# Sums of squares on GpSimd, unread extra products and turned stick-breaking values in a four-layer transformer kernel

### What is the reference?

```python
def rms_norm(x, w):
    xf = x.astype(jnp.float32)
    y = xf * lax.rsqrt(jnp.mean(xf * xf, axis=-1, keepdims=True) + RMS_EPS)
    return (y * w.astype(jnp.float32)).astype(x.dtype)

def swiglu(h, w_in, w_out):
    gate, up = jnp.split(h @ w_in, 2, axis=-1)
    return (jax.nn.silu(gate) * up) @ w_out

# one layer: mixer, then feed-forward, each as
#   h = rms_norm(x, norm_w[...]) * (1.0 + scale) + shift
#   x = x + gate * rms_norm(part(h), norm_w[...])

def stick_breaking_attention(q, k, v):   # half of the second layer's mixer, one block of queries
    z = jnp.einsum('bqhd,bkhd->bhqk', qb, k).astype(jnp.float32) * scale
    strict = kpos[None, :] < tq[:, None]
    log_1m = jnp.where(strict, jax.nn.log_sigmoid(-z), 0.0)
    after = lax.cumsum(log_1m, axis=3, reverse=True) - log_1m
    w = jnp.where(strict, jnp.exp(jax.nn.log_sigmoid(z) + after), 0.0)
    o = jnp.einsum('bhqk,bkhd->bqhd', w.astype(dt), v)
```

### Which lines change?

- For the four norms in front of the feed-forward parts, GpSimd squares the chunks of X and adds them up (`x_squares`), and TensorE makes one product with ones, behind the first two gate/up tiles; ScalarE's eight squares and seven of TensorE's products go. GpSimd's weight transfers (`side`) are issued around that. One weight split of ScalarE's comes earlier (before the wait of the first gate).
- TensorE gets products that nobody reads (`spare`): nine before each feed-forward part; three before, one between and six behind the sums of each mixer after the first; three in the first mixer's compressed branch; and, in the attention steps, one wherever the projections woven in have run out (`filled`).
- In stick-breaking the values are the stationary operand, so that the result stands turned in banks 1 and 3; ScalarE and VectorE split it from there. Two copies and four of the eight chunk transposes of that mixer go.

```diff
+            def spare(b, n):
+                claim(b)
+                q.wait_ge(s_con, 16)
+                for _ in range(n):
+                    mm(banks[b][:, 0:S], ones, cosT)
+
+            def filled(fill, b):
+                yield from fill
+                while True:
+                    spare(b, 1)
+                    yield
...
@@ ffn (TensorE)
                     for b, h, l in two:
                         for c in range(2):
                             step(b, h, l, c, kc)
-                    stat_add(2 * s, kc)
+                claim(6)
+                rel[6] = [(s_ln, 2 * s + 1)]
+                q.wait_ge(s_xs, KC * (f + 1))
+                mm(banks[6][:, 0:S], ones, SUMQ[:, :]).then_inc(s_st, 1)
...
@@ compress, compressed (TensorE)
                             if l == 7:
+                                if x == 0:
+                                    spare(3, 1)
                                 yield
...
                         t.then_inc(s_csc, 1)
                         yield
+                        spare(3, 1)
                         yield
...
-                weave(attend(ab_steps(), 0), f)
+                weave(attend(ab_steps(), 0), filled(f, 2))
...
-                weave(attend(cd_steps(), 1), f)
+                weave(attend(cd_steps(), 1), filled(f, 2))
...
@@ fourth (TensorE, stick-breaking)
-                    mm(banks[1][:, hs], w[:, 0:128], v[0])
-                    mm(banks[3][:, hs], w[:, 128:256], v[0], stop=False)
-                    mm(banks[3][:, hs], w[:, 256:384], v[1], start=False).then_inc(s_sv, 1)
-                    rel[1], rel[3] = [(s_ob, 1)], [(s_ob, 2)]
+                    if h % 4 == 0:
+                        claim(b)
+                        rel[b] = [(s_ol, 8 + 7 + h // 4)]
+                    mm(banks[b][r:r + 64, c0:c0 + 256], v[0], w[:, 0:256], stop=False)
+                    mm(banks[b][r:r + 64, c0 + 128:c0 + 256], v[1], w[:, 256:384], start=False).then_inc(s_sv, 1)
...
-                weave(stick(), twice(f))
+                weave(stick(), twice(filled(f, 2)))
                 drain(f)
-                drain(transposed(1))
-                out_proj(s, 1)
+                drain(transposed(1, range(4), (4, 5, 6, 2)))
+                out_proj(s, 1, (0, 1, 2, 3) + tuple(4 + c for c in STICK_OUT))
...
-                weave_before(attend(hy_steps(m), m), f)
+                weave_before(attend(hy_steps(m), m), filled(f, 2))
...
@@ tensor, the loop over s
                 if s and s % 2 == 0:
+                    spare(2, 3)
                     for c in range(KC):
                         stat_add(2 * s, c)
+                        spare(2, 1 if c < KC - 1 else 6)
+                elif s:
+                    spare(4, 9)
...
@@ scaled_h, ffn (ScalarE)
-                    square(2 * s, c, X[:, c, :])
...
                     next_tile()
+                    if j == 0:
+                        split_high(at.tile + AHEAD - 1)
...
@@ mixer_cd (VectorE; ScalarE copies each chunk's high part likewise)
-                for qt in range(2):
-                    q.wait_ge(s_sv, 8)
-                    e.tensor_copy(O[:, qt, 512:1024], banks[1 + 2 * qt][:, :]).then_inc(s_ob, 1)
-                drain(transposed(1))
+                drain(transposed(1, range(4), (4, 5, 6, 2)))
+                for n, c in enumerate(STICK_OUT):
+                    q.wait_ge(s_oh, 8 + 4 + n + 1)
+                    tt(HL[:, 4 + c, :], stick_out(c), HH[:, 4 + c, :].bitcast(F), ALU.subtract).then_inc(s_ol, 1)
...
@@ gpsimd
+            def x_squares(s):
+                f = s // 2
+                q.wait_ge(s_st, ST0[2 * s])
+                for c in range(KC):
+                    q.wait_ge(s_x, 8 * (s - 1) + c + 1)
+                    x = X[:, c, :]
+                    if c == 0:
+                        e.tensor_tensor(SUMQ[:, :], x, x, ALU.mult).then_inc(s_xs, 1)
+                        continue
+                    q.wait_ge(s_xs, KC * f + c)
+                    e.tensor_tensor(SQ[0][:, :], x, x, ALU.mult).then_inc(s_xq, 1)
+                    q.wait_ge(s_xq, (KC - 1) * f + c)
+                    e.tensor_tensor(SUMQ[:, :], SUMQ[:, :], SQ[0][:, :], ALU.add).then_inc(s_xs, 1)
+
+            at = Bag()
+            at.side = 0
+            for s in range(1, 8, 2):
+                side(side_done[s - 1] + MRING)
+                x_squares(s)
+            side(len(SIDE))
```

More of the change, by code:

```diff
@@ L153, in width, with stat_counts @@
     return TW
+def stat_counts():
+    squares, sums = [0], [0]
+    for which in range(16):
+        odd_x = which % 4 == 2
+        squares.append(squares[-1] + (0 if odd_x else KC))
+        sums.append(sums[-1] + (2 if which % 2 else 1 if odd_x else KC))
+    return squares, sums
+SQ0, ST0 = stat_counts()
 class On:
@@ L185 @@
 STEP0 = [0, 24, 32, 40]
+STICK_OUT = (0, 2, 1, 3)
 def numbers(tiles):
@@ L359, in build @@
         s_mask = sem("tri_mask")
+        s_xs = sem("x_squares_summed")
+        s_xq = sem("x_square")
         s_pool = sem("pool_own")
@@ L518, in o_ready, with stick_out @@
                 return ((s_oa, 2), (s_on, 8), (s_oa, 4), (s_oa, 6))[m]
-            return ((s_on, 6), (s_ob, 2), (s_ob, 4), (s_ob, 6))[m]
+            return ((s_on, 6), None, (s_ob, 2), (s_ob, 4))[m]
+        def stick_out(c):
+            return banks[(1, 3)[c // 2]][:, 256 * (c % 2):256 * (c % 2) + 256]
         def drain(*gens):
@@ L571, in stat_add @@
                 q.wait_ge(s_con, 16)
-                q.wait_ge(s_sq, 8 * which + c + 1)
+                q.wait_ge(s_sq, SQ0[which] + c + 1)
                 mm(banks[6][:, 0:S], ones, SQ[c % 2][:, :], start=(c == 0), stop=(c == KC - 1)).then_inc(s_st, 1)
@@ L580, in stat_sum @@
                 mm(banks[6][:, 0:S], ones, SUMQ[:, :], stop=False).then_inc(s_st, 1)
-                q.wait_ge(s_sq, 8 * which + 8)
+                q.wait_ge(s_sq, SQ0[which] + 8)
                 mm(banks[6][:, 0:S], ones, SQ[1][:, :], start=False).then_inc(s_st, 1)
@@ L892, in fourth @@
                     v = [cd.VD[:, kt, 64 * h:64 * h + 64] for kt in range(2)]
-                    hs = slice(64 * h, 64 * h + 64)
+                    r, b, c0 = 64 * (h % 2), (1, 3)[h // 4], 256 * (h // 2 % 2)
                     q.wait_ge(s_zw, h + 1)
                     q.wait_ge(s_take, TAKEN[1, "M", 1 if h < 4 else 2, 1])
-                    if h == 0:
-                        claim(1)
-                        claim(3)
-                    mm(banks[1][:, hs], w[:, 0:128], v[0])
-                    mm(banks[3][:, hs], w[:, 128:256], v[0], stop=False)
-                    mm(banks[3][:, hs], w[:, 256:384], v[1], start=False).then_inc(s_sv, 1)
-                    rel[1], rel[3] = [(s_ob, 1)], [(s_ob, 2)]
+                    if h % 4 == 0:
[3 more added lines that the diff above has]
+                    mm(banks[b][r:r + 64, c0 + 128:c0 + 256], v[1], w[:, 256:384], start=False).then_inc(s_sv, 1)
                 def stick():
@@ L1047, in square @@
             def square(which, c, src):
-                n = 8 * which + c
-                if which % 2 == 0:
-                    q.wait_ge(s_st, 5 * which + c - 1)
+                if which % 2 == 0 and c >= 2:
+                    q.wait_ge(s_st, ST0[which] + c - 1)
                 elif c < 2:
-                    q.wait_ge(s_st, 5 * which + 3)
+                    q.wait_ge(s_st, ST0[which])
                 else:
@@ L1057, in rstd @@
             def rstd(which):
-                q.wait_ge(s_st, 5 * which + 8 if which % 2 == 0 else 5 * which + 5)
+                q.wait_ge(s_st, ST0[which + 1])
                 e.activation(LN[:, :], banks[6][:, 0:S], ACT.Ln, scale=1.0 / D, bias=eps).then_inc(s_ln, 1)
@@ L1148, in transposed @@
                     src = banks[ring[n % len(ring)]][:, 0:S]
-                    q.wait_ge(s_tr, 8 * m + n0 + n + 1)
+                    q.wait_ge(s_tr, (0, 8, 12, 20)[m] + n0 + n + 1)
                     if scale_of is None:
@@ L1297, in mixer_cd @@
                 drain(f)
-                drain(transposed(1))
+                drain(transposed(1, range(4), (4, 5, 6, 2)))
+                q.wait_ge(s_sv, 8)
+                for n, c in enumerate(STICK_OUT):
+                    if n >= 2:
+                        q.wait_ge(s_ol, 8 + 4 + n - 1)
+                    copy(HH[:, 4 + c, :], stick_out(c)).then_inc(s_oh, 1)
                 out_proj(s)
@@ L1446, in scalar @@
                 rstd(2 * s + 1)
+        side_done = {}
         def vector(e):
@@ L1548, in add_square @@
                 n = 6 * s + c - 1
-                q.wait_ge(s_sq, 8 * (2 * s + 1) + c + 1)
+                q.wait_ge(s_sq, SQ0[2 * s + 1] + c + 1)
                 if c == 1:
-                    q.wait_ge(s_st, 10 * s + 8)
+                    q.wait_ge(s_st, ST0[2 * s + 1])
                     tt(SUMQ[:, :], SQ[0][:, :], SQ[1][:, :], ALU.add).then_inc(s_qs, 1)
@@ L1578, in residual @@
             def residual(s):
+                side_done[s] = at.half // 2
```

(17 more changed lines are left out.)

### What does the profiler show before the change?

One profiled execution on the slowest core, in us unless ns is written; L12 is line 12 of the kernel. 1 busy time (PEld: TensorE's weight loads), 2 busy tenths in 40 slices (PEclk: granted clock), 3 DMA queues, 4 the chain that ended last, 5 costly groups with the idle time before them and its releaser, 6 DMA issues.

```text
span 1523.1 us, 24863 instructions
## 1 busy us (share of the span) xinstructions
PE 1364.2 (90%) x10452; PEld 1299.0 (85%) x10452; DVE 966.8 (63%) x1640; ACT 658.7 (43%) x1062; POOL 23.0 (2%) x48
## 2 busy tenths in 40 slices
PE   2899789999988787999988988999998998899996
PEld 0788688999968787999978878899996887899996
DVE  5667967886567566766466476566556556566654
ACT  1334345444354444444344354544444444444442
POOL 0000000000000000000000000000000000000000
PEclk9977699999989999999999798999999989999999
DMA  9836436767536543543534223354453322245451
GB/s 385 280 121 252 167 111 228 270 253 253 207 147 221 187 145 112 193 179 147 199 132 149 100 94 111 118 187 177 166 199 139 125 83 85 110 166 194 150 185 53
DMA packets 41196, 258.24 MB, mean 170 GB/s; under 512 B 4587, under 2 KB 6795, under 8 KB 16508
## 3 DMA queue, kind: packets, MB, share of 16 engines
q1 hardware_dynamic: 34320, 211.53, 38.4%
q0 software_dynamic: 5856, 42.21, 7.5%
q10 hardware_dynamic: 908, 2.91, 0.5%
HBM read 255.29 MB, written 1.08 MB: 168 GB/s over the span
## 4 chain that ended last, share of the span: by engine, by line
PE 74%; DVE 14%; ACT 7%; issue 3%; DMA 2%; SPq 0%; DVEq 0%; ACTq 0%
PE bank L558 22%; PE bank L559 21%; PE bank L560 21%; PE bank L563 8%; DVE t L1459 7%; ACT t L1036 3%; DVE t L1462 3%; DMA t<-wall 2%; DVE t L1489 2%; PE bank L766 1%; DVE t L1721 1%; ACT t L1045 1%; PE bank L736 1%; ACT t L1169 1%; DVE t L1736 1%
## 5 line engine op out<-in xcount | busy, mean ns | idle before, releaser
L558 PE MATMUL bank<-t 128*128 128x256 f32 (+1 forms) x3056 | 884.1, 289 | 51.2 <-DVE t L1462 29.8
L560 PE MATMUL bank<-t 128*128 128x256 f32 (+1 forms) x3056 | 872.3, 285 | 0.0
L559 PE MATMUL bank<-t 128*128 128x256 f32 (+1 forms) x3056 | 871.7, 285 | 0.0
L1459 DVE TENSOR_TENSOR t<-t 128x256 f32<-128x256 f32 (+7 forms) x583 | 579.1, 1006 | 231.2 <-ACT t L1036 181.8
L558 PEld LDWEIGHTS bank<-t 128*128 128x128 f32 x3056 | 588.1, 192 | 62.9 <-issue 46.7
L559 PEld LDWEIGHTS bank<-t 128*128 128x128 f32 x3056 | 588.9, 193 | 1.3
L560 PEld LDWEIGHTS bank<-t 128*128 128x128 f32 x3056 | 587.7, 192 | 0.3
L1036 ACT ACTIVATE t<-t 128x2048 fp32r<-128x2048 f32 (+3 forms) x213 | 364.5, 1713 | 51.7 <-PE bank L560 46.5
L563 PE MATMUL bank<-t 128*128 128x256 f32 (+10 forms) x1058 | 208.3, 371 | 75.5 <-DMA t<-consts 24.5
L563 PEld LDWEIGHTS bank<-t 128*128 128x128 f32 (+4 forms) x1058 | 149.7, 221 | 108.9 <-issue 34.4
L1459 DVE TENSOR_TENSOR t<-bank,t 128x256 f32<-128x256 f32 (+6 forms) x234 | 101.5, 441 | 146.2 <-PE bank L560 100.8
(11 more groups left out here) (82 smaller groups left out, 275.2 us busy)
## 6 DMA issues: line engine op xcount, KB each, us to landing
t<-wall SPq DMA_DIRECT2D x150, 1024.0 KB, 4.9
t<-wall SPq DMA_DIRECT2D x64, 704.0 KB, 4.0
t<-wall POOLq DMA_DIRECT2D x40, 1024.0 KB, 5.9
t<-wall SPq DMA_DIRECT2D x6, 512.0 KB, 3.6
t<-scratch SPq DMA_DIRECT2D x1, 2048.0 KB, 9.3
t<-wall SPq DMA_DIRECT2D x2, 576.0 KB, 3.6
t<-xin ACTq DMA_DIRECT2D x1, 1024.0 KB, 9.8
out<-t SPq DMA_DIRECT2D x1, 1024.0 KB, 3.9
```

Source lines behind the costliest of these rows:

```text
L558: e.matmul(out, lh, rh, start=first, stop=False, skip_group_check=True)
L559: e.matmul(out, lh, rl, start=False, stop=False, skip_group_check=True)
L560: return e.matmul(out, ll, rh, start=False, stop=last, skip_group_check=True)
L1459: return e.tensor_tensor(out, a, b, op)
```

### How fast was the old version?

| | before |
|---|---|
| time, median of 3 | 1529.73 us |
| the profiled execution: own time, span | 1524.88 us, 1523.1 us |
| TensorE busy | 1364.2 us (90%) |
| VectorE busy | 966.8 us (63%) |
| ScalarE busy | 658.7 us (43%) |
| GpSimd busy | 23.0 us (2%) |
| mean granted TensorE clock | 0.937 |
| chain that ended last | TensorE 74%, VectorE 14%, ScalarE 7%, no visible wait 3%, DMA 2% |

### What was predicted before the run?

TensorE was taken to bound the kernel outside layer openings and attention, at about 0.12 us a product. Gains of 16 + 3 + 3 + 2 = 24 us gave 1506 us, 8 times in 10 between 1488 and 1522.

### Faster or slower?

The kernel now needs 1.1% more time.

The kernel after took 1545.15 us (median of 5, 1537.19 to 1547.71), the kernel before beside it 1529.0 us (1525.22 to 1529.96): a ratio of 1.0107, 95% interval 1.0079 to 1.0135, so about 16 us slower, where 24 us less was forecast. The profiled execution of the kernel after is the fastest of its five (own time 1537.19 us, span 1535.3 us); the other four took 1544.38 to 1547.71 us. So its trace shows some 12 of the 16 us.

What follows compares the result with a forecast made beforehand.

Steps and rivals of the forecast that it cites:

- VectorE's residual, 1.1 us a chunk plus a weight split, then sets the pace.: Feed-forward openings: VectorE's residual becomes the limit, so 4 of 6 us gained per opening are kept.
- The 16 us that four openings were to give: Feed-forward openings of four layers: fewer sums and a held clock save 16 us together.
- The rival named: Feed-forward openings: GpSimd needs 1.5 us per operation, TensorE stands at its single sum; 1538 us; slower given 0.07.
- the 12.6 us of the estimate: Feed-forward openings: GpSimd's fifteen operations, at twice VectorE's 0.42 us, need 12.6 us, about as long as two tiles' products.
- Taking seven of the eight sums away: Feed-forward openings: seven of TensorE's eight sums of squares go, at 0.59 us each, saving 4.1 us at most.
- the sum: Whole kernel: gains of 16 + 3 + 3 + 2 = 24 us.
- If they hold the clock: Feed-forward openings: if nine extra products hold the clock, about 22 products formerly at half clock give back 2 us.
- The mixers' openings (3 us forecast): Openings of mixers: extra products between the sums use what full clock returns; 1 us gained each, 3 us.
- The first mixer (2 us forecast): First mixer, clock 0.50: three extra products after the clock's fall gain 2 us, VectorE being nearly as full.
- The second mixer's end (3 us forecast): Stick-breaking mixer's end: turned values drop copies, transposes and a wait, 4 us, less 1 us for extra products inside.

### Why was the prediction wrong?

The forecast was 1506 us, 24 us faster; measured were 1545.15 us, 16 us slower (ratio 1.0107, 1.0079 to 1.0135). **Two causes are shown, and the larger is that GpSimd's squares of X slow VectorE, which sets the pace of the feed-forward openings.** With the squares put back on ScalarE and the eight sums on TensorE, all else as changed, the ratio was 1.0033: GpSimd's part costs 0.0074 x 1527 = 11 us. The second is a weight split that the change brings forward on ScalarE: with it put back too, the ratio was 0.9980, another 8 us. Without these two parts, the rest of the change is a small gain, 3 us (interval 1 to 5 us): what the openings gain is in part lost in the second mixer's stage, for reasons that stay open (below).

- **The step that failed: "VectorE's residual, 1.1 us a chunk plus a weight split, then sets the pace."** That VectorE sets the pace was right; the 1.1 us was read from the trace of before, where GpSimd does nothing in the openings. The forecast gave GpSimd's fifteen operations a duration and put their effect on VectorE at nothing. With GpSimd at work a chunk took 2.02 us, VectorE's addition 0.95 us instead of 0.42 us, and its instructions in one opening 17.50 us instead of 11.66 us. When GpSimd's fifteen operations were added to the kernel with squares on ScalarE, with nobody reading their result, VectorE's instructions again took 17.51 us and the time rose by 16 us. So the price is VectorE's slower running itself, and no wait for GpSimd's result. The 16 us that four openings were to give became a loss of 1.7 us in the profiles (86.35 to 88.09 us); with the extra products and the squares left on ScalarE they were a gain of 6 us (80.30 us).

- The rows look like turns and not like an even sharing: an addition of GpSimd's that began 0.63 us into a VectorE split lasted 2.65 us instead of 0.80 us, until 0.58 us after the split's end; VectorE's next operation took 0.94 us instead of 0.48 us. The Trainium skill, SBUF — State Buffer, section "Who interferes with whom", states that a VectorE instruction with two SBUF inputs contends with a GpSimd instruction that reads SBUF, and that the port pair they share is an exclusive lock. This trace agrees (0.95 us against 0.42 us, 2.65 us against 0.80 us). VectorE's scalings, additions and splits of the residual all read two tensors in SBUF. That the runs show the slowing is one thing; that it comes from these ports is the page's account of it, which no run here tests by itself.

- **The rival named was the right outcome with the wrong mechanism.** It had GpSimd at 1.5 us an operation and TensorE standing at the single sum, 1538 us. GpSimd took 0.61 to 2.65 us an operation, 13.65 us busy in an opening, near the 12.6 us of the estimate; its last addition ended at 233.77 us in the first opening and the sum ran at 235.45 us, and 1.7 to 3.0 us lay between them in all four. TensorE never waited for it.

- Taking seven of the eight sums away was put at 4.1 us an opening at most, and little of that came out. With GpSimd at work in both, the four openings took 92.86 us with eight sums (and the squares on ScalarE) and 88.09 us with one: 1.2 us each, a clock of 0.93 against 1.00 in the first of them included. GpSimd's work cost more than that: with eight sums and GpSimd idle an opening took 20.1 us, with one sum and GpSimd at work 21.5 to 22.6 us.

- **A term was missing: the split in front of the first gate.** The two lines were in the diff and had no price in the sum. ScalarE's 1.90 us split came before the table load (1.28 us) and the Silu, VectorE's chain behind the Silu came later, and with it the next low split, for which TensorE stood 3.84 us instead of 2.26 us. From rstd to the fourth tile's products the first part took 9.57 us with the split in front and 7.99 us with it behind; over the four parts the difference is 5.1 us. Behind the longer stand the granted clock fell as well: with the squares on ScalarE in both kernels, to 0.57 to 0.69 over 4 us in all four parts with the split in front, in one part of four with it behind. Both together made the four bodies 9.7 us longer in the profiles (739.2 against 729.6 us), 8 us in the times.

- "If they hold the clock" held: in the openings the granted clock was 0.85 to 0.92 before and 1.00 with the extra products and no work on GpSimd, and the four openings fell from 86.35 to 80.30 us, 1.5 us each (2 us forecast). With GpSimd at work two of the four openings fell to 0.92 again in the profile.

- The mixers' openings (3 us forecast) gave nothing. The three stretches from rstd to rstd went together from 27.55 to 28.69 us: the extra products use up what the full clock returns (6.73 us for the sums at a clock of 1.00, 6.89 us before at 0.59), and VectorE's 4.86 us behind them stay.

- The first mixer (2 us forecast) gave nothing: the clock is 0.50 between 100 and 110 us before and after, and from its rstd to the next the stage took 177.0 us before and 177.9 us after in the profiles.

- The second mixer's end (3 us forecast) gave no gain, and its stage became longer. In the profiled execution it took 9.7 us more (145.5 to 155.2 us), and the extra products woven into the stick-breaking steps seemed the main cause, since its late steps grew. Alone in the kernel before, they cost 2 us (ratio 1.0015, 1.0002 to 1.0028; a step 4.70 us instead of 3.78 us). Taken out of the changed kernel, they gave 4 us (stage 149.4 us), and putting the old form of the values back gave 4 us too (stage 152.0 us), both with intervals that overlap the changed kernel's. Part of the 9.7 us is no matter of this stage's code: the same code took 155.2 us at a mean granted clock of 0.93 in the changed kernel, 150.0 us at 0.98 with the squares on ScalarE. But at 0.97, with the squares and the split both put back, it still took 151.7 us, 6 us more than before, as much as the openings of that kernel gained (86.35 to 80.24 us). So a loss is left in this stage, and how the woven products and the turned values share it stays open.

- Also open: the profiled execution of the changed kernel was 8 us faster than its median (mean granted clock 0.951, the other four 0.944 to 0.947). Where those 8 us lie is not known. For that reason the two profiled spans show only 5.5 us of the 11 us that GpSimd's part costs (1535.3 us, and 1529.8 us with the squares on ScalarE): 7.8 us less in the openings and 5.2 us less in the second mixer's stage, 7.5 us more elsewhere.

### What carries over to other kernels?

Before work moves to an idle engine, ask which operands it shares with the engine that sets the pace: "idle" GpSimd cost VectorE 5.8 us an opening for 13.65 us of its own work, and only a run with that work unread told contention from lateness. Price every moved line of a diff: a split of 1.9 us moved ahead of a Silu in four places cost 8 us, a part of it as clock that fell behind TensorE's longer stand. Extra products for the clock pay where TensorE would stand anyway, and cost where they stand inside a step that another engine waits for.

### What was not expected of the hardware?

- Two elementwise streams on VectorE and GpSimd slow one another: VectorE's addition of 128x256 float32 went from 0.42 to 0.95 us, its 128x2048 subtraction from 2.28 to 2.70 us, a GpSimd addition from 0.80 to 2.65 us.
- A higher mean clock and a longer time can go together: 0.937 and 1523.1 us of span before, 0.951 and 1535.3 us after.
- The same stage of the same code differed by 5 us between two kernels that differ elsewhere (155.2 us at a mean granted clock of 0.93, 150.0 us at 0.98), so one profile of one stage is weak evidence for a cause of that size.
